# A two-layer HGRN and sliding-window trunk: the order of the projections inside a step

## What was changed

Forget logits and HGRN queries take places 0 to 3 of the ring, attention queries, keys and values places 4 to 6. The rotary products on VectorE go behind the attention gate and the masked scores of the step before. On ScalarE tanh writes `Xb` once the keys of its half are made and the last decay column has been copied to the new tile `xe`; the squares of the input go into `PTr` and behind the HGRN queries. On GpSimd the scaling of the state by `qe` goes behind the normalisation of the output, and on the DMA queue the transpose of the next input goes ahead of the store.

```diff
-tk = qs[:].rearrange("p a t -> p (a t)")[:, 0:256].rearrange("p (i c) -> p i c", i=4)
+tk = PTr[:, 0, 0:256].rearrange("p (i c) -> p i c", i=4)
...
         if g < N:
+            e.wait_ge(e_qa, 2 * (g + 1))
+            e.dma_start_transpose(out=qaT[:], in_=qa[:]).then_inc(d_qaT, 16)
             e.wait_ge(e_kdup, g + 1)
-            e.wait_ge(e_qa, 2 * (g + 1))
-            e.dma_start_transpose(out=qaT[:], in_=qa[:]).then_inc(d_qaT, 16)
...
-        if m >= 1:
-            x_dst = x1 if (m - 1) < NT and NL > 1 else out
-            e.wait_ge(e_yadd, m)
-            e.dma_start(out=x_dst[rows(m - 1), :], in_=xr[:]).then_inc(d_st, 16)
         if g + 1 < N:
             e.wait_ge(p_zh, 2 * (g + 1))
             e.wait_ge(e_xn, g + 2)
             e.dma_start_transpose(out=xT[:], in_=xn[:]).then_inc(d_xT, 16)
...
+            e.wait_ge(e_yadd, m)
+            e.dma_start(out=x_dst[rows(m - 1), :], in_=xr[:]).then_inc(d_st, 16)
+        if g + 2 < N:
+            load_x(g + 2)
...
         gp, jp = (g, j - 4) if j >= 4 else (g - 1, j + 11)
         if gp >= 0:
             if jp <= 1:
-                e.wait_ge(c_rot, 2 * gp + jp + 1)
-            elif jp == 2:
+                e.wait_ge(c_th, 2 * gp + jp + 1)
+            elif jp <= 3:
+                e.wait_ge(c_qs, 2 * gp + jp - 1)
+            elif jp <= 5:
+                e.wait_ge(c_rot, 2 * gp + jp - 3)
+            elif jp == 6:
                 e.wait_ge(c_VA, gp + 1)
                 e.wait_ge(c_krot, gp + 1)
-            elif jp <= 4:
-                e.wait_ge(c_th, 2 * gp + jp - 2)
-            elif jp <= 6:
-                e.wait_ge(c_qs, 2 * gp + jp - 4)
             elif jp <= 8:
                 e.wait_ge(c_ga, 2 * gp + jp - 6)
             elif jp <= 10:
...
         l = g // NT
         new = g % NT == 0 and g < N
-
-        if new and m >= 0:
+        if g < N:
+            e.wait_ge(d_xT, 16 * (g + 1))
+            if new:
+                e.wait_ge(d_w[l]["f"], 16)
+            channels_out(g, 0, CF, p_f)
+        if m >= 0:
             qk_cur(m, 1)
+        if g < N:
+            channels_out(g, 1, CF + 512, p_f)
+            if new:
+                e.wait_ge(d_w[l]["q"], 16)
+            channels_out(g, 2, CQ, p_q)
+            channels_out(g, 3, CQ + 512, p_q)
+        if m >= 0:
             pv(m, 1)
+        if g < N:
+            if new:
+                e.wait_ge(d_w[l]["qa"], 16)
+            tokens_out(g, 4, CQA, 512, p_qa)
+        if m >= 0:
             scores(m, 0)
             scores(m, 1)
         if g < N:
-            e.wait_ge(d_xT, 16 * (g + 1))
-            if new:
-                e.wait_ge(d_w[l]["qa"], 16)
-            tokens_out(g, 0, CQA, 512, p_qa)
-        if m >= 0 and not new:
-            qk_cur(m, 1)
-        if g < N:
-            tokens_out(g, 1, CQA + 512, 512, p_qa)
+            tokens_out(g, 5, CQA + 512, 512, p_qa)
             if new:
                 e.wait_ge(d_w[l]["kv"], 16)
-            tokens_out(g, 2, CKV, 256, p_kv)
-            if new:
-                e.wait_ge(d_w[l]["f"], 16)
-            channels_out(g, 3, CF, p_f)
-        if m >= 0 and not new:
-            pv(m, 1)
-        if g < N:
-            channels_out(g, 4, CF + 512, p_f)
-        if m >= 0 and not new:
-            scores(m, 0)
-            scores(m, 1)
-        if g < N:
-            if new:
-                e.wait_ge(d_w[l]["q"], 16)
-            channels_out(g, 5, CQ, p_q)
-            channels_out(g, 6, CQ + 512, p_q)
+            tokens_out(g, 6, CKV, 256, p_kv)
         if m >= 0:
             hgrn_out(m, 0)
             hgrn_kv(m, 0)
...
     def x_squares(g):
         e.wait_ge(d_x, 16 * (g + 1))
         if g:
-            e.wait_ge(e_kt, 2 * (g - 1))
-            e.wait_ge(e_Sp, np_(g - 1))
+            e.wait_ge(e_pv, 4 * (g - 1))
             e.wait_ge(e_xms, g)
-        e.activation(out=Xf[:, 0:1024], in_=xt[:], func=AF.Square, accum_out=ssx[:]).then_inc(e_xsq, 1)
+        e.activation(out=PTr[:, 1, :], in_=xt[:], func=AF.Square, accum_out=ssx[:]).then_inc(e_xsq, 1)
     x_squares(0)
     e.wait_ge(i_lbd, 1)
         m = g - 1
         l = g // NT
         if g < N:
-            if g + 1 < N:
-                x_squares(g + 1)
             for h in range(2):
                 e.wait_ge(p_f, 2 * g + h + 1)
-                e.wait_ge(e_kt, 2 * g)
-                e.wait_ge(e_Sp, np_(g))
-                e.wait_ge(e_xsq, min(g + 2, N))
-                e.activation(out=th[:, h4(h), :], in_=R[(15 * g + 3 + h) % 4][:].rearrange("p (a t) -> p a t", a=4), func=AF.Tanh, scale=0.5).then_inc(c_th, 1)
-        if g < N:
+                if m >= 0:
+                    e.wait_ge(e_kt, 2 * m + h + 1)
+                    e.wait_ge(e_xe, m + 1)
+                e.activation(out=th[:, h4(h), :], in_=R[(15 * g + h) % 4][:].rearrange("p (a t) -> p a t", a=4), func=AF.Tanh, scale=0.5).then_inc(c_th, 1)
             for h in range(2):
                 e.wait_ge(p_q, 2 * g + h + 1)
                 e.wait_ge(e_qt, 2 * g)
-                e.wait_ge(e_kr, g + 1)
-                e.activation(out=qs[:, h4(h), :], in_=R[(15 * g + 5 + h) % 4][:].rearrange("p (a t) -> p a t", a=4), func=AF.Silu).then_inc(c_qs, 1)
+                e.activation(out=qs[:, h4(h), :], in_=R[(15 * g + 2 + h) % 4][:].rearrange("p (a t) -> p a t", a=4), func=AF.Silu).then_inc(c_qs, 1)
+        if g + 1 < N:
+            x_squares(g + 1)
         for h in range(2):
             if m >= 0:
                 e.wait_ge(e_O, 2 * m + h + 1)
...
         def weights_cur(gq):
+                e.wait_ge(e_kr, g + 1)
...
                 e.wait_ge(e_Sp, np_(m) + 1)
                 e.wait_ge(e_O, 2 * m)
                 e.tensor_copy(out=S_bf[:].rearrange("p a v -> p (a v)"), in_=Tst[:]).then_inc(e_Sbf, 1)
-        if m >= 0:
-            state(m, 0)
-            sum_squares(m, 0)
-            state(m, 1)
-            sum_squares(m, 1)
+        if g < N:
+            e.wait_ge(d_cs, 16 * (g + 1))
+        for h in range(2):
+            if g < N:
+                dst = [PTr[:, h, i * 256:(i + 1) * 256].rearrange("p (a c) -> p a c", a=8) for i in range(4)]
+                e.wait_ge(p_qa, 2 * g + h + 1)
+                if m >= 0:
+                    e.wait_ge(e_pv, 4 * m + 2 + 2 * h)
+                if h == 1:
+                    e.wait_ge(e_xsq, min(g + 2, N))
+                rot_products(R[(15 * g + 4 + h) % 4][:], dst, 8).then_inc(c_rot, 1)
+            if m >= 0:
+                state(m, h)
+                sum_squares(m, h)
+        if g < N:
+            KV = R[(15 * g + 6) % 4]
+            e.wait_ge(p_kv, g + 1)
+            e.wait_ge(e_qa, 2 * g + 1)
+            rot_products(KV[:, 0:128], [tk[:, i, :].rearrange("p (a c) -> p a c", a=2) for i in range(4)], 2).then_inc(c_krot, 1)
+            if g < 2:
+                e.wait_ge(i_ones, 2)
+            if m >= 0:
...
         last = g == NT - 1 and NL > 1
         if last:
             e.wait_ge(d_cast, 16 * 24)
-            weights("qa", p_qa, 2)
-            weights("kv", p_kv, 1)
+            weights("f", p_f, 2)
+            weights("q", p_q, 2)
+        if g + 1 < N:
+            x_root(g + 1)
         if g == 1:
             e.wait_ge(d_xT, 16 * 2)
             e.dma_start(out=Wout[:], in_=w_out[0].rearrange("(c p) n -> p c n", p=128)).then_inc(d_w[0]["o"], 16)
-        if g < N:
-            qav = qa[:].rearrange("p (a t c) -> p a t c", a=16, t=2)
-            kk = [tk[:, i, :].rearrange("p (a c) -> p a c", a=2) for i in range(4)]
-            kdv = kdup[:].rearrange("p g u (t c) -> p g u t c", t=2)
-            e.wait_ge(d_xT, 16 * (g + 1))
-            for h in range(2):
+        qav = qa[:].rearrange("p (a t c) -> p a t c", a=16, t=2)
+        kk = [tk[:, i, :].rearrange("p (a c) -> p a c", a=2) for i in range(4)]
+        kdv = kdup[:].rearrange("p g u (t c) -> p g u t c", t=2)
+        for h in range(2):
+            if g < N:
+                e.wait_ge(d_xT, 16 * (g + 1))
                 tt = [PTr[:, h, i * 256:(i + 1) * 256].rearrange("p (a c) -> p a c", a=8) for i in range(4)]
                 e.wait_ge(c_rot, 2 * g + h + 1)
                 e.tensor_tensor(out=qav[:, 8 * h:8 * h + 8, 0, :], in0=tt[0], in1=tt[1], op=ALU.subtract)
                 e.tensor_tensor(out=qav[:, 8 * h:8 * h + 8, 1, :], in0=tt[2], in1=tt[3], op=ALU.add).then_inc(e_qa, 1)
-                if h == 0:
-                    e.wait_ge(c_krot, g + 1)
-                    e.wait_ge(d_kT, 16 * g)
-                    e.tensor_tensor(out=kdv[:, :, 0, 0, :], in0=kk[0], in1=kk[1], op=ALU.subtract)
-                    e.tensor_tensor(out=kdv[:, :, 0, 1, :], in0=kk[2], in1=kk[3], op=ALU.add).then_inc(e_kr, 1)
-                    e.wait_ge(e_kr, g + 1)
-                    e.tensor_copy(out=kdup[:, :, 1, :], in_=kdup[:, :, 0, :]).then_inc(e_kdup, 1)
-            if g + 1 < N:
-                x_root(g + 1)
-            if last:
-                weights("f", p_f, 2)
+            if m >= 0:
+                e.wait_ge(e_red, 2 * m + h + 1)
```

(73 more changed lines are left out.)

## The computation

```python
def hybrid_layer(x, w_in, w_out, g_pre, g_post, lb, g_head, sinks):
    h = rms_norm(x, g_pre)
    proj = h @ w_in            # q_h f_h i_h z_h (1024 each), q_a 1024, k_a 128, v_a 128, z_a 1024
    # HGRN branch, 8 heads of 128: f = lb + (1-lb)*sigmoid(f_h)
    #   S_t = diag(f_t) S_{t-1} + (1-f_t) i_t^T ;  o_t = S_t^T silu(q_h)
    o_h = rms_norm(hgrn2(q_h, f_h, i_h, lb), g_head) * silu(z_h)
    # attention branch: 16 query heads of 64, 2 key heads, rotary, window 128, a sink per head
    o_a = sliding_window_attention(rotary(q_a), rotary(k_a), v_a, sinks) * silu(z_a)
    y = concatenate([o_h, o_a]) @ w_out
    return x + rms_norm(y, g_post)
# two layers; x is (16, 2048, 1024) float32
```

## Where the time went without the edit

| what | value |
|---|---|
| time, median of 3 runs | 2681.67 us (2630.59 to 2756.36) |
| the profiled execution: its own time / its span | 2622.6 us / 2621.1 us |
| spans of the eight cores | 2597.0 to 2621.1 us |
| mean granted TensorE clock of a core | 0.954 to 0.961 |
| busy: PE / DVE / ACT / POOL | 2273.4 / 1686.8 / 1372.2 / 1340.5 us |

### Its profile

The page is one execution under the profiler, slowest core; times in us unless marked ns, Lnnn a source line. Parts: engine busy times, 40 slices in busy tenths (PEclk is TensorE's granted clock), DMA queues, the critical chain, the costliest instruction groups (busy, mean ns, idle before and its releaser), DMA issues.

```text
span 2621.1 us, 66409 instructions; the slowest of 8 cores (2597.0 to 2621.1 us)
## 1 busy us (share of the span) xinstructions
PE 2273.4 (87%) x19856; PEld 1359.3 (52%) x19856; DVE 1686.8 (64%) x4424; ACT 1372.2 (52%) x2804; POOL 1340.5 (51%) x1704
## 2 busy tenths in 40 slices
PE   2578989899899999989778999999899999899985
PEld 1235555555555555555545555555555555555553
DVE  1256667667666766766647667667666766766764
ACT  0335555555555555555435555555555555555553
POOL 1135565555555555555544554555555455455554
PEclk8889999999999999999989999999999999999997
DMA  9774655554454444333585333333343333333322
GB/s 162 122 119 97 110 89 109 101 102 98 95 109 83 100 91 91 77 84 89 122 197 157 84 66 87 82 75 76 84 88 65 85 84 64 89 80 75 78 76 66
DMA packets 409725, 249.40 MB, mean 95 GB/s; under 512 B 370080, under 2 KB 371232, under 8 KB 408736
## 3 DMA queue, kind: packets, MB, share of 16 engines
q1 hardware_dynamic: 394656, 193.23, 34.0%
q0 software_dynamic: 14720, 51.91, 10.4%
HBM read 158.03 MB, written 50.86 MB: 80 GB/s over the span
## 4 chain that ended last, share of the span: by engine, by line
DVE 22%; POOL 22%; PE 19%; issue 16%; ACT 11%; DMA 7%; DVEq 1%; another core or an unknown queue 1%; POOLq 1%; ACTq 1%; SPq 0%
PE R L262 12%; POOL Gb L783 6%; POOL xr L786 5%; ACT Gb L514 5%; DVE O L600 4%; POOL Tst L853 4%; DVE Gb L649 3%; PE R L254 3%; DVE ssh L635 3%; ACT PTr L507 2%; DVE kt L657 2%; DMA qaT<-xn 2%; POOL msy L774 2%; DMA OaT<-O 2%; POOL rsh L848 2%
## 5 line engine op out<-in xcount | busy, mean ns | idle before, releaser
L254 PE MATMUL R<-Win,xT 128*128 128x512 bf16 (+1 forms) x4608 | 1008.9, 372 | 62.2 <-DMA xT<-xn 39.9
L254 PEld LDWEIGHTS R<-Win,xT 128*128 128x128 bf16 x4608 | 434.5, 99 | 533.6 <-issue 112.6
L262 PE MATMUL R<-xT,Win 128*128 128x128 bf16 x8192 | 536.2, 230 | 189.5 <-DVE Gb L620 145.8
L262 PEld LDWEIGHTS R<-xT,Win 128*128 128x128 bf16 x8192 | 504.8, 103 | 214.4 <-issue 208.3
L760 POOL TENSOR_TENSOR qt<-qs,Qb 128x256 bf16<-128x256 f32 x128 | 87.4, 683 | 527.3 <-ACT Qb L525 527.3
L613 DVE TENSOR_TENSOR PTr<-PTr,prv 128x512 bf16<-128x512 bf16 x240 | 145.9, 646 | 309.5 <-ACT PTr L501 309.0
L649 DVE TENSOR_TENSOR_SCAN Gb<-scm,Gb 128x520 f32<-128x520 bf16 x128 | 159.0, 1242 | 190.8 <-ACT Gb L514 190.8
L344 PE MATMUL R<-Wout,OhT 128*128 128x512 bf16 x1024 | 256.4, 385 | 11.4 <-DMA OhT<-O 11.4
L344 PE MATMUL R<-Wout,OaT 128*128 128x512 bf16 x1024 | 242.6, 380 | 3.6 <-DVE Wout L555 3.6
L514 ACT ACTIVATE Gb<-Xb,fa,fb 128x128 f32<-128x128 f32 x512 | 210.2, 485 | 60.0 <-POOL Gb L788 59.8
L450 ACT ACTIVATE Xb<-xt 128x1024 f32<-128x1024 f32 x64 | 67.7, 1057 | 287.9 <-DVE kt L658 268.5
(11 more groups left out here) (97 smaller groups left out, 3887.7 us busy)
## 6 DMA issues: line engine op xcount, KB each, us to landing
xt<-x SPq DMA_DIRECT2D x64, 512.0 KB, 3.7
xr<-x SPq DMA_DIRECT2D x64, 512.0 KB, 4.7
x<-xr SPq DMA_DIRECT2D x32, 512.0 KB, 3.1
out<-xr SPq DMA_DIRECT2D x32, 512.0 KB, 3.1
w<-w_in POOLq DMA_DIRECT2D x16, 800.0 KB, 9.0
Win<-w_in POOLq DMA_DIRECT2D x6, 2048.0 KB, 64.2
Win<-w POOLq DMA_DIRECT2D x6, 2048.0 KB, 20.2
Wout<-w_out POOLq DMA_DIRECT2D x1, 4096.0 KB, 33.0
```

The source lines that it names most:

```text
L254: mm = e.matmul(P_[:, 0:n], lhsT=xT[:, c, :], rhs=Win[:, c, c0:c0 + n], start=(c == 0), stop=(c == 7))
L262: mm = e.matmul(P_[:, a * 128:(a + 1) * 128], lhsT=Win[:, c, c0 + a * 128:c0 + (a + 1) * 128], rhs=xT[:, c, :], start=(c == 0), stop=(c == 7))
```

## Forecast, written ahead of the run

TensorE was taken to bound the kernel, idling only at the seam of its steps; 2.4 us saved in 62 steps gives 149 us, 2622.6 to about 2474 us profiled, plus about 1% for a median: 2500 us, range 2420 to 2600.

## On the chip

Change in run time: -4.5%.

The changed kernel is faster: 2533.39 us, median of 4 runs (2501.07 to 2565.3), beside 2656.53 us for the kernel before, measured again with it; the ratio is 0.955, 95% interval 0.946 to 0.963.

What follows compares the result with a forecast made beforehand.

Steps and rivals of the forecast that it cites:

- 62 steps: Whole kernel: 2.4 us of TensorE idle saved in each of 62 steps, giving 149 us.
- TensorE idles at the seam of two steps: Ahead of the first two forget blocks: 2.50 and 0.96 us idle; of 3.46 us, 2.4 goes, 1.0 stays in new waits.
- The logs start 2 to 3 us earlier in the step: State scaling of 1.90 us goes behind the clearing; logs start 2 to 3 us earlier, with scan, masks and output half.
- the way to 2740 us: Tanh reaches attention queries late, VectorE's rotary products delay head norm and output: 1 us more per step; slower given 0.07.

## Looking back

### Why the prediction was right in direction and in its sum, and what it mis-sized

The forecast was 2500 us with 2420 to 2600 us as its range, from 2.4 us saved in each of 62 steps; measured were 2533.39 us and a ratio of 0.955 (0.946 to 0.963). The profiled execution went from 2622.6 to 2501.1 us, 121.5 us less where 149 us were counted. That the sum came near is in part luck, because two errors of size cancelled: 26 steps of the second layer gave 86.8 us and the last seven of the first 23.0 us, 3.3 us each, while 19 steps of the first layer gave 2.0 us together. The other 10 us lie at the start, the change of layers and the end.

**Main cause.** Before, each step's vector, scalar and GpSimd work formed a loop with TensorE that was longer than TensorE's own work. GpSimd normalises the output and then clears the tile of the logs; the logs lead to the scan, the masks and, behind them, VectorE's reading of the second half of the output projection. The first forget logits need the PSUM bank that this reading frees, and for it TensorE stood idle about 2.50 us in each step, with up to 0.96 us more in some for the rotary products. The change shortens the loop by two parts: the projections that need no late reader come first, and 1.90 us of state scaling leave the path. In the second layer the step fell from 38.55 to 35.21 us. With the scaling alone moved behind the normalisation it was 37.48 us; with everything but that 37.41 us. The two parts alone give 1.07 and 1.14 us, together 3.34: these numbers fit a loop with two holders, where either one, taken out while the other still holds, returns only a part. The smaller moves (the squares, tanh, the DMA queue) came with the order of the projections and were not taken apart.

**TensorE idles at the seam of two steps, 3.46 us, and 1.0 us of it stays: right in kind, wrong in size.** The 3.46 us are those of one step; the second wait stood in 29 steps only, and over the span the two came to 173.1 us, 2.8 us a step. The wait for the rotary products is gone and only the second query half still waits for the late output half, 1.73 us in one step of the second layer and 31.0 us in 23 steps, 1.35 us each. Before, the two waits took 59.8 us in 21 steps there, 2.85 us each, so they fell by 1.5 us, not 2.4. The rest of the 3.34 us, estimated from the times between the starts of neighbouring matmuls: about 0.7 us of short gaps inside the output projection, where TensorE waited for exponentials, and about 0.9 us in matmuls that ran at the lower clock; about 0.2 us is spread out.

**The logs start 2 to 3 us earlier in the step: right in kind, and more than that.** In one step of each kernel they started 33.65 us behind the step's first projection before (1083.23 less 1049.58) and 31.37 us behind it after (1857.72 less 1826.35), 2.28 us earlier; but that step after is a late one, and the means of 26 steps of the second layer are 34.03 and 30.46 us, 3.57 us earlier. The forecast folded this into the 2.4 us. Moving the scaling back raised the step by 2.20 us and the kernel to 0.990 of the time before: this small part decides over most of the gain.

**The clock was left out.** Behind the 2.50 us of idle the granted clock fell from 2.4 to 1.2 GHz in some of the steps, 13 times between 1600 and 2400 us on the slowest core, and the first forget block of such a step, 1.95 us at the full clock, took up to 3.5 us. After the change it stays at 1.00 through that stretch. Twenty useless matmuls in the gap of the kernel before also held it at 1.00 and made the kernel faster, ratio 0.990 (0.987 to 0.994): in that kernel the clock alone is worth about 0.5 us a step, and what it gives inside the full change was not taken apart. The Trainium skill, "TensorE: Matmul & The Clock Gate", section "What's actually happening", says that "the default state is throttled, and activity releases the throttle"; the traces agree, with 0.97 granted where TensorE pauses 2.50 us each step and 1.00 where it pauses 1.35 us.

**The step that failed: "62 steps".** The sum took every step as alike. Over 19 steps of the first layer with casts the gain was 0.11 us a step on the slowest core (38.31 to 38.20 us) and, core by core, between 0.15 us lost and 0.84 us gained, not 2.4. The change had moved GpSimd's work so that each background cast of the second layer's weights was issued just ahead of the transpose of the HGRN output, which then landed 7.6 us after its issue instead of 3.1; TensorE waited for it 67.9 us in 23 steps. With 21 of 24 casts left out the first layer stepped in 35.25 us and the kernel took 2441.24 us, ratio 0.929; with all casts kept, but issued at the end of GpSimd's step, 35.47 us and 2440.34 us, ratio 0.928 (0.922 to 0.934). The kernel before did not gain from leaving them out (ratio 1.006): its slow transpose was that of the attention queries, for which TensorE waited 4.1 us in all over 22 steps, though it landed only shortly ahead of its use. So the change is worth about 7%, and a transfer that nobody had looked at took 2.7 points of it back. The Trainium skill, "Trainium Kernel Development and Optimization", section "Key Constraints", has transfers of all issuing engines "run on the same 16 DMA engines and interleave"; the slow transposes beside a cast agree with that, but whether it was the engines or the queue that held them was not tried.

**Tanh comes late and stalls the attention queries (the way to 2740 us): did not happen.** The copy of the last decays ended at 1831.65, 5.3 us into the step; ScalarE waited 45.0 us in 60 times for the keys, but no wait of TensorE on tanh stands in the trace. The forecast had a copy on GpSimd as finished at 1092.95, ahead of TensorE's stall: it starts there and ends at 1093.14, inside the stall, which runs from 1092.82 to 1095.32. The later rotary products cost TensorE 2.5 us in 4 waits for the transposed queries in the second layer.

### What to carry to other kernels

When a change moves one engine's list, look at everything that the list carries past, transfers in the background above all: here the same 24 casts cost nothing or 60 us, by the place of their issue alone. A stretch of the trace without them, here the second layer, shows what the change is worth. In a loop over several engines take the parts out one by one and together; each alone gave a third of what both gave, and the saving need not show at the wait that one aims at.

### What was not expected of the hardware

- Behind a gap of 2.50 us in TensorE's work, once a step, the granted clock fell to 1.2 GHz in some steps and not in others, 13 times between 1600 and 2400 us (21 steps). With the scaling alone moved the gap was 2.1 us, and it fell 17 times in the same stretch. With the scaling alone moved back there were two gaps a step, of 1.5 and 1.6 us, and it never fell. About 2.3 us of useless matmuls in the gap of 2.50 us kept it at 2.4 GHz and shortened the step from 38.55 to 38.07 us.
- Behind a casting transfer one transpose by DMA held its queue several us instead of 1.2: over 200 to 1050 us `qaT` 5.0 us in the median in the kernel before, `OhT` 4.8 after the change, `OaT` 5.7 with the casts moved. In nearly every step it was the one issued 1.0 to 2.8 us behind the cast. One issued closer to it, `kT` in the first two kernels, mostly left the queue in 1.15 us but landed late: after the change 8.0 us from its issue in the median, and 2.3 us with the casts moved.
